# Memory projections of a two-layer decoder step: fp32 matmuls replaced by three fp32r passes of high and low parts

### What is the reference?

```python
def rmsnorm(x, g):
    xf = x.astype(jnp.float32)
    y = xf * lax.rsqrt(jnp.mean(xf * xf, -1, keepdims=True) + EPS)
    return (y * g.astype(jnp.float32)).astype(x.dtype)

def mem_kv(mem, g, w):                  # mem (1, 256, 1024), g (1024,), w (1024, 1024)
    b = mem.shape[0]
    return (rmsnorm(mem, g) @ w).reshape(b, MEM_LEN, X_HEADS, X_HEAD_DIM)
...
    mem_k_prompt = jnp.stack([mem_kv(mem_prompt, norm_mem[l], xa_wk[l]) for l in range(DEPTH)])
    mem_v_prompt = jnp.stack([mem_kv(mem_prompt, norm_mem[l], xa_wv[l]) for l in range(DEPTH)])
```

### What does the change do?

All eight groups join `SPLIT`. The memory tokens are kept once, without the norm vector, as a high part (ACT, from PSUM) and a low part (DVE). The norm vector of the layer is multiplied into the weights, as the scale of ACT's high part and as the scalar of DVE's low part, so each of these is two instructions of 512 columns instead of one of 1024. `project_kv` runs three fp32r passes for each 128 x 128 x 512 product. The making of the parts (`kv_hi`, `kv_lo`) is put at fixed places in the two engines' streams, and a slot of the block ring comes free when the low part has been made. ACT no longer makes parts of later weights in `tile` before the last group of the memory.

```diff
@@ -65,6 +65,7 @@
 
 
 SPLIT = {"out0", "xo0", "down", "out1", "xo1", "q0", "q1", "f", "q", "i", "g"} | {f"{kind}{i}" for kind in ("gate", "up") for i in range(6)}
+SPLIT |= {f"kv{g}" for g in range(8)}
 SPLIT_NORMS = {2: "q0", 4: "gate0", 6: "f", 8: "q1"}
 PARTS, _made = {}, 0
 for _name, _n in (("out0", 2 * DC), ("q0", DC), ("xo0", DC), ("gate0", DC), ("down", FC), ("f", DC), ("out1", DC), ("q1", DC), ("xo1", DC)):
@@ -85,6 +86,7 @@
         hid_hi_, hid_lo_ = parts_at("hid_hi", RING * BLK, FC * T), parts_at("hid_lo", RING * BLK + FC * T, FC * T)
         z_hi_, z_lo_ = parts_at("z_hi", RING * BLK + 10368, DC * T), parts_at("z_lo", RING * BLK + 4224, 7 * T)
         z_lo7_ = parts_at("z_lo7", PERS + 3 * 2112, T)
+        mem_hi_ = parts_at("mem_hi", PERS + 2 * 2112, DC * MEM)
 
         ar = ctx.enter_context(nc.sbuf_tensor("arena", [P, ARENA], F32))
         wr_ = ctx.enter_context(nc.sbuf_tensor("weight_parts", [P, QRING, 2, QF], F32R))
@@ -183,7 +185,7 @@
         rsg = split(at(PERS + 2 * 2112, 2 * T), 2)
         mem_in = at(PERS + 2 * 2112, 2048).rearrange("p (m n) -> p m n", m=2)
         mem_sq = at(SC + 16580, D)
-        MG = [split(at(PERS + o_ * 2112, 2048), DC) for o_ in (3, 2)]
+        mem_hi, mem_lo = split(mem_hi_[:, :], DC), split(xr_[:, 0:DC * MEM], DC)
         kv_tile = at(SC + 6336, 1024).rearrange("p (m n) -> p m n", m=2)
         v_sq = split(at(SC + 12996, 2112), DC)
         ysum = split(at(SC + 24392, 64), DC)
@@ -444,12 +446,22 @@
 
 
             goal = needed(n)
+            if goal <= 4 * len(KV):
+                return range(made, made)
             while goal < min(needed(n) + lead, len(quarters)):
                 old = quarters[goal][0] - RING
                 if old >= 0 and blocks[old][4] is not None and blocks[old][4] > n:
                     break
                 goal += 1
             return range(made, max(made, goal))
+
+        def kv_gain(q):
+
+            g_ = next((g for g in range(8) if n_of(f"kv{g}") == quarters[q][4]), None)
+            if g_ is None:
+                return None
+            c = 4 * (quarters[q][0] - kv_last[g_] + 1) + 2 * quarters[q][1]
+            return [gain(MEM_G, KV[g_][0], c + k) for k in range(2)]
 
         def quarter_of(q):
 
@@ -855,16 +867,24 @@
 
             def project_kv(g, half):
 
-                w = next_block()
-                for m in range(2):
-                    b = take(n_of(f"kv{g}", m)) if half == 0 else bank(n_of(f"kv{g}", m))
-                    for k in range(KB):
-                        last = mm(b, MG[KV[g][0]][:, KB * half + k, m * P:(m + 1) * P], w[:, k, :],
-                                  start=(half == 0 and k == 0), stop=(half == 1 and k == KB - 1))
-                    if half:
-                        last.then_inc(tile_done, 1)
-                    elif m:
-                        last.then_inc(part_used, 1)
+                for k0 in (KB * half, KB * half + 2):
+                    q = at_quarter[0]
+                    at_quarter[0] += 1
+                    pe.wait_ge(lo_made, q + 1)
+                    _, hi, lo = quarter_of(q)
+                    for m in range(2):
+                        b = take(n_of(f"kv{g}", m)) if k0 == 0 else bank(n_of(f"kv{g}", m))
+                        for k in range(2):
+                            x_h, x_l = (x[:, k0 + k, m * P:(m + 1) * P] for x in (mem_hi, mem_lo))
+                            part = slice(k * SL, (k + 1) * SL)
+                            mm(b, x_h, hi[:, part], start=(k0 + k == 0), stop=False)
+                            mm(b, x_h, lo[:, part], start=False, stop=False)
+                            last = mm(b, x_l, hi[:, part], start=False, stop=(k0 + k == DC - 1))
+                        if k0 == DC - 2:
+                            last.then_inc(tile_done, 1)
+                        elif m:
+                            last.then_inc(part_used, 1)
+                at_block[0] += 1
 
             def transposes(n, items):
 
@@ -947,7 +967,7 @@
             last.then_inc(tile_done, 1)
 
             pe.wait_ge(S("dt_by_act"), 3)
-            pe.wait_ge(S("mem_by_act"), 5)
+            pe.wait_ge(S("mem_lo_made"), 1)
             for j in range(2):
                 for i in range(2):
                     tr(ps[:, 5, (2 * j + i) * 16:(2 * j + i) * 16 + 16], dtr[i][:, j * P:(j + 1) * P], ident[0:16, 0:16])
@@ -1424,7 +1444,12 @@
                         sem, value = quarters[q - QRING][3]
                         act.wait_ge(sem, value)
                     raw_q, hi, _ = quarter_of(q)
-                    f(hi, raw_q, ACT.Copy).then_inc(S("dense_hi_made"), 1)
+                    gains = kv_gain(q)
+                    if gains is None:
+                        f(hi, raw_q, ACT.Copy).then_inc(S("dense_hi_made"), 1)
+                    else:
+                        f(hi[:, 0:SL], raw_q[:, 0:SL], ACT.Copy, scale=gains[0])
+                        f(hi[:, SL:2 * SL], raw_q[:, SL:2 * SL], ACT.Copy, scale=gains[1]).then_inc(S("dense_hi_made"), 1)
                     hi_count[0] = q + 1
 
             def first_hi(name):
@@ -1495,9 +1520,8 @@
                         last = f(mem_in[:, m, :], mem_in[:, m, :], ACT.Copy, scale=mrs[:, m:m + 1])
                     last.then_inc(S("mem_by_act"), 1)
             act.wait_ge(S("mem_turned"), 1)
-            for l in range(2):
-                for c in range(DC):
-                    last = f(MG[l][:, c, :], ps[:, 4 + c // 2, (c % 2) * MEM:(c % 2 + 1) * MEM], ACT.Copy, scale=gain(MEM_G, l, c))
+            for c in range(DC):
+                last = f(mem_hi[:, c, :], ps[:, 4 + c // 2, (c % 2) * MEM:(c % 2 + 1) * MEM], ACT.Copy)
             last.then_inc(S("mem_by_act"), 1)
             act.wait_ge(S("dt_by_dve"), 1)
             f(dtr[3], dtr[3], ACT.Exp, scale=-1.0).then_inc(S("dt_by_act"), 1)
@@ -1543,12 +1567,19 @@
                     act.wait_ge(S("kv_stored"), 16 * g)
                 copies(f"kv{g}", [kv_tile[:, m, :] for m in range(2)])
 
+            def kv_hi(q):
+
+                make_hi([q, q + 1])
+
+            kv_hi(0)
             for i in range(6):
                 lmat(i)
+                kv_hi(2 * i + 2)
                 if i == 2 or i == 4:
                     kv_out(i // 2 - 1)
             kv_out(2)
             lmat(6)
+            kv_hi(14)
             kv_out(3)
             lmat(7)
             copies("sfT", [ssm_o[:, 4 * i:4 * i + 4, :].rearrange("p c n -> p (c n)") for i in range(2)])
@@ -1561,11 +1592,15 @@
 
             act.wait_ge(S("variance_done"), 1)
             f(rs, ps[:, 5, 0:T], ACT.Sqrt, bias=eps_c, scale=1.0 / D).then_inc(S("v_root"), 1)
-            kv_out(4)
-            kv_out(5)
+            kv_hi(16), kv_hi(18)
             for c in range(DC):
                 act.wait_ge(S("v_scaled"), c + 1)
                 f(V[:, c, :], V[:, c, :], ACT.Identity, bias=par[:, LNB + c:LNB + c + 1]).then_inc(S("v_normed"), 1)
+            kv_hi(20), kv_hi(22)
+            kv_out(4)
+            kv_hi(24), kv_hi(26)
+            kv_out(5)
+            kv_hi(28), kv_hi(30)
             kv_out(6)
             for i in range(4):
                 b = tile(n_of("vtm", i))
@@ -1781,7 +1816,15 @@
                 for q in qs:
                     raw_q, hi, lo = quarter_of(q)
                     dve.wait_ge(S("dense_hi_made"), q + 1)
-                    TT(lo, raw_q, hi.bitcast(F32), ALU.subtract).then_inc(lo_made, 1)
+                    gains = kv_gain(q)
+                    if gains is None:
+                        TT(lo, raw_q, hi.bitcast(F32), ALU.subtract).then_inc(lo_made, 1)
+                    else:
+                        for k in range(2):
+                            part = slice(k * SL, (k + 1) * SL)
+                            last = STT(out=lo[:, part], in0=raw_q[:, part], scalar=gains[k], in1=hi[:, part].bitcast(F32),
+                                       op0=ALU.mult, op1=ALU.subtract)
+                        last.then_inc(lo_made, 1)
                     lo_count[0] = q + 1
 
             def first_lo(name):
@@ -1871,6 +1914,11 @@
                 if c4 == 0:
                     dve.wait_ge(S("mem_by_act"), 3)
                     v.reciprocal(mrs[:, 0:2], mrs[:, 2:4]).then_inc(S("mem_rs_ready"), 1)
+            dve.wait_ge(S("mem_by_act"), 5)
+            for c in range(DC):
+                last = TT(mem_lo[:, c, :], ps[:, 4 + c // 2, (c % 2) * MEM:(c % 2 + 1) * MEM], mem_hi[:, c, :].bitcast(F32),
+                          ALU.subtract)
+            last.then_inc(S("mem_lo_made"), 1)
             tail = conv_tail.rearrange("p (c t) -> p c t", c=CC)
             v.tensor_copy(tail[:, :, 0:3], raw[:, :, TP:TP + 3])
             v.tensor_copy(tail[:, :, 3:11], raws[:, :, 3, :]).then_inc(S("tail_ready"), 1)
@@ -1951,10 +1999,18 @@
                 last.then_inc(S("y_ssd_used"), 1)
 
             dve.wait_ge(empty["a"], emptied(n_of("cb"))[1])
+            def kv_lo(q):
+
+                make_lo([q, q + 1])
+
             weigh(0)
```

(15 more changed lines are left out.)

### What does the profiler show before the change?

How to read it: one execution, slowest core, us unless ns; L and a number is a source line. 1 busy time by engine, 2 the same in 40 slices (tenths; PEclk the granted TensorE clock), 3 DMA queues, 4 the chain that set the end, 5 groups by cost and what they waited for, 6 DMA issues and landing times.

```text
span 2178.4 us, 30071 instructions
## 1 busy us (share of the span) xinstructions
PE 2007.7 (92%) x10789; PEld 1648.4 (76%) x10789; DVE 1498.2 (69%) x2172; ACT 1218.9 (56%) x1609; POOL 143.4 (7%) x171
## 2 busy tenths in 40 slices
PE   7989998898799988978986999999999999999996
PEld 6774646774799988968565888888888888888875
DVE  2404644464466456556634999999999999999997
ACT  3331122432444445434223888888888888888875
POOL 2000311002000000121100000000000000000110
PEclk9999997997899999979886999999999999999998
DMA  6334664646454634477525999999999999999993
GB/s 162 118 98 129 208 208 141 223 146 219 139 191 149 211 112 131 155 252 274 209 98 195 381 369 379 376 378 382 367 379 373 389 364 383 369 385 375 372 386 116
DMA packets 236095, 560.25 MB, mean 257 GB/s; under 512 B 10662, under 2 KB 13954, under 8 KB 236006
## 3 DMA queue, kind: packets, MB, share of 16 engines
q1 hardware_dynamic: 213422, 474.87, 61.4%
q0 software_dynamic: 22592, 84.26, 11.4%
HBM read 529.57 MB, written 29.62 MB: 257 GB/s over the span
## 4 chain that ended last, share of the span: by engine, by line
PE 81%; DVE 8%; DMA 5%; ACT 2%; issue 2%; POOL 0%; DVEq 0%; ACTq 0%; POOLq 0%
PE banks L1378 9%; PE banks L1380 9%; PE banks L1379 9%; PE banks L828 6%; PE banks L829 6%; PE banks L830 6%; PE banks L796 6%; PE banks L862 5%; PE banks L1371 5%; PE banks L1369 5%; PE banks L1370 5%; PE banks L882 2%; DVE weight_parts L1784 1%; DMA arena<-in_state_hgrn 1%; PE banks L1388 1%
## 5 line engine op out<-in xcount | busy, mean ns | idle before, releaser
L2400 DVE TENSOR_TENSOR weight_parts<-arena,weight_parts 128x1024 fp32r<-128x1024 f32 x672 | 805.4, 1231 | 63.3 <-ACT weight_parts L1733 32.6
L1733 ACT ACTIVATE weight_parts<-arena 128x1024 fp32r<-128x1024 f32 x672 | 700.9, 1061 | 145.7 <-PE banks L1380 92.0
L1378 PE MATMUL banks<-weight_parts,token_parts 128*128 128x512 f32 x896 | 356.3, 398 | 7.9 <-DVE weight_parts L2400 7.9
L828 PE MATMUL banks<-token_parts,weight_parts 128*128 128x264 f32 x992 | 299.8, 302 | 57.9 <-DVE token_parts L1828 22.7
L1380 PE MATMUL banks<-weight_parts,token_parts 128*128 128x512 f32 x896 | 350.1, 391 | 0.0
L1379 PE MATMUL banks<-weight_parts,token_parts 128*128 128x512 f32 x896 | 349.6, 390 | 0.0
L1427 ACT ACTIVATE weight_parts<-arena 128x1024 fp32r<-128x1024 f32 (+1 forms) x158 | 162.0, 1035 | 252.9 <-PE banks L830 154.7
L829 PE MATMUL banks<-token_parts,weight_parts 128*128 128x264 f32 x992 | 293.4, 296 | 0.0
L830 PE MATMUL banks<-token_parts,weight_parts 128*128 128x264 f32 x992 | 293.2, 296 | 0.0
L1784 DVE TENSOR_TENSOR weight_parts<-arena,weight_parts 128x1024 fp32r<-128x1024 f32 (+1 forms) x158 | 185.6, 1196 | 146.5 <-ACT weight_parts L1427 146.3
L828 PEld LDWEIGHTS banks<-token_parts,weight_parts 128*128 128x128 f32 x992 | 199.2, 201 | 64.9 <-issue 39.3
(11 more groups left out here) (451 smaller groups left out, 2391.9 us busy)
## 6 DMA issues: line engine op xcount, KB each, us to landing
arena<-in_moe_w_gate SPq DMA_DIRECT2D x112, 1024.0 KB, 7.7
arena<-in_moe_w_up SPq DMA_DIRECT2D x112, 1024.0 KB, 7.9
arena<-in_moe_w_down SPq DMA_DIRECT2D x112, 1024.0 KB, 7.4
arena<-in_ev_w_in SPq DMA_DIRECT2D x18, 1024.0 KB, 5.1
arena<-in_cache_mem_k POOLq DMA_DIRECT2D x16, 1024.0 KB, 5.5
arena<-in_cache_mem_v POOLq DMA_DIRECT2D x16, 1024.0 KB, 5.4
arena<-in_od_w_in SPq DMA_DIRECT2D x16, 1024.0 KB, 5.6
arena<-in_ffn_w_gate SPq DMA_DIRECT2D x10, 1024.0 KB, 5.1
```

Source lines behind the costliest of these rows:

```text
L828: mm(b[:, 0:T], hi[:, part], hi_x(c), start=(c == 0), stop=False)
L1378: mm(out, xh, hi[:, cols], start=(c == 0), stop=False)
L1733: f(wr_[:, q % QRING, 0, :], quarter(q), ACT.Copy).then_inc(S("hi_made"), 1)
L2400: TT(wr_[:, q % QRING, 1, :], quarter(q), wr_[:, q % QRING, 0, :].bitcast(F32), ALU.subtract) \
```

### What were the times without the change?

| | |
|---|---|
| time, median of 3 runs | 2175.64 us (2173.76 to 2179.91) |
| span of the profiled execution | 2178.4 us |
| TensorE (PE) busy | 2007.7 us, 92% of the span |
| VectorE (DVE) busy | 1498.2 us, 69% |
| ScalarE (ACT) busy | 1218.9 us, 56% |
| L862, matmuls of the memory projections, 256 instructions | 112.5 us busy, 162.0 to 337.2 us from the start |
| L1427, high part of one dense quarter (128 x 1024), ACT | 1035 ns each |
| L1784, low part of one dense quarter, DVE | 1196 ns each |
| granted TensorE clock, 160 to 340 us | 1.00 in every window of 20 us |

### What did the forecast say?

TensorE was to wait on VectorE's and ScalarE's in-order streams: first half's saving eaten, second half 18 us of waits against 13.7 us saved, clock 3 us, output parts about 1 us; sum about +8 us, 2184 us, range 2165 to 2195.

### Did it help?

Change in run time: +0.52%.

The changed kernel takes 2186.11 us (median of 6 runs, 2181.13 to 2191.85), the kernel before beside it 2174.72 us (6 runs, 2169.40 to 2179.91). The ratio is 1.0052, 95% interval 1.0036 to 1.0067: slower by half a per cent, some 11 us.

A forecast was written before the change was run, and what follows sets the result against it.

The forecast's parts named there:

- A block of weights falls from 6.87 to 5.15 us: Memory projections on TensorE: 24 fp32r passes a block take 5.15 us instead of 6.87; sixteen blocks give 27.5 us.
- VectorE needs 2.4 us for the low parts of a block: Memory projections: VectorE makes two low parts per block, 1.18 us each; ScalarE needs about as much.
- The first block starts 3.6 us late: Start of memory projections: VectorE is occupied until 164.6 us, so TensorE starts at about 165.8 instead of 162.2.
- Stalls among the SSD steps of 10 us: SSD stage: bank copies behind high parts and second chunk's weighing behind low parts stall 10 us.
- the 13.7 us that eight blocks save: SSD stage: TensorE's saving on eight blocks, 13.7 us, is eaten by the stalls with the late start.
- In the second layer's groups TensorE waits 18 us: Second half, from the fifth group: first block some 10 us later, further waits after it; 18 us against 13.7 saved.
- the scaling of v: Fifth group: its second block waits for VectorE's scaling, part of 6.4 us of reciprocal and scaling.
- low parts behind the last two sample states: Second half: these low parts in VectorE's stream stall TensorE again by about 2 us each.
- The clock may cost 3 us more: Second half: after TensorE's long idle stretch the granted clock falls, which may cost 3 us more.
- The output projection's first parts now come later: Output projection: its first parts now come after the squares, costing about 1 us.
- The way to a faster kernel: VectorE's sample states start early enough for TensorE to keep most of 27.5 us, ending near 2162 us; chance of faster 0.25.

### Why was the prediction right?

The forecast was slower, 2184 us by +8 us, with a chance of 0.45 as the likeliest of three outcomes, and the kernel became slower, 2186.11 us by +11.4 us (ratio 1.0052, interval 1.0036 to 1.0067). The main cause: the high and low parts stand at places in ScalarE's and VectorE's in-order streams where TensorE has to wait for them. It waited 29.0 us between 150 and 372 us, beside 8.6 us in the kernel before, and behind five of these eight waits its passes ran at the lower clock. Two runs show it. With the same instructions in another order (parts made before VectorE's sample states, bank copies ahead of later parts) the kernel took 2165.49 us, 0.9968 of the kernel before (0.9951 to 0.9985), with 13.3 us of waits. Without VectorE's low parts, TensorE's passes left as they are, it took 2166.06 us, 0.9969 (0.9956 to 0.9983).

That mechanism is the one forecast. Step by step, the forecast first:

- A block of weights falls from 6.87 to 5.15 us on TensorE, and sixteen blocks give 27.5 us: mis-sized. Passes of fp32r start 0.233 us apart at the upper clock where the passes inside an fp32 matmul took 0.215 us, so a block is 5.6 us and sixteen give 20.3 us at most. The trace of the kernel before had a nearer price: the fp32r passes of the same shape in its expert matmuls start 0.227 us apart, which makes 5.4 us a block.

```profile
1400.04 0.39 PE L1378 MATMUL banks<-weight_parts,token_parts 128*128 128x512 f32 x1
1400.27 0.39 PE L1379 MATMUL banks<-weight_parts,token_parts 128*128 128x512 f32 x1
```

- VectorE needs 2.4 us for the low parts of a block: they took 2.73 us, and 5.13 us once beside an instruction of GpSimd.
- The first block starts 3.6 us late, since VectorE is occupied: right, TensorE waited 3.7 us there.
- Stalls among the SSD steps of 10 us, with the late start, eat the 13.7 us that eight blocks save: the waits besides the late start were 6.1 us (0.8 and 2.3 for banks behind ScalarE's high parts, 0.9 and 2.0 for low parts), less than forecast. But the saving was 10.2 us, and the clock fell twice: the first twelve passes took 5.3 instead of 2.8 us, and the states and the three passes behind them 4.35 instead of 2.4 us. The stretch came out 4.8 us longer, not even (2.3 us longer in another trace with the same code there).
- In the second layer's groups TensorE waits 18 us: 19.2 us by the trace, right in sum. The first was 13.1, not 10 us. The block behind it did not wait for the scaling of v. The waits put down to low parts behind the last two sample states, 4.2 and 1.9 us, were for PSUM banks: ScalarE's copies stood behind high parts, which waited for weights (7.3 and 3.5 us).

```profile
315.72 0.72 ACT L1451 ACTIVATE weight_parts<-arena 128x512 fp32r<-128x512 f32 x1 [7.30 <-DMA arena<-in_xa_wv]
320.82 1.05 ACT L1475 ACTIVATE arena<-banks 128x512 f32<-128x512 f32 x2
321.54 0.77 PE L880 MATMUL banks<-weight_parts,mem_hi 128*128 128x512 f32 x1 [4.21 <-ACT arena L1475]
```

- The clock may cost 3 us more in these groups: about 5.4 us, an estimate from 11 passes at 0.427 us after each of two waits and six after a third, each 0.194 us over the upper clock's.
- The output projection's first parts now come later, about 1 us: wrong in sign. From the transposes of the v rows to the sums behind the gate matmuls the kernel became 5.8 us shorter (28.5 to 22.7), since TensorE's wait of 6.4 us for ScalarE's copy of the last rows is gone. ScalarE no longer converts three quarters of the output weights (2.95 us) ahead of that copy, and waited 3.0 instead of 6.8 us for the last store. Before, and changed:

```profile
345.22 2.95 ACT L1427 ACTIVATE weight_parts<-arena 128x1024 fp32r<-128x1024 f32 x3 [6.82 <-DMA out_mem_v<-arena]
356.61 1.06 ACT L1475 ACTIVATE arena<-banks 8x512 f32<-8x512 f32 x2 [3.05 <-DMA out_mem_v<-arena]
```

- The way to a faster kernel, that VectorE's sample states start early enough: they did not start earlier. TensorE reached u 2.6 us later.

So the mechanism was right, and that the sum came out 3.4 us off is in part luck. The saving was 7 us too large and the clock, about 10 us over both layers' groups, some 7 us too cheap. The end, 6.8 us better than forecast, 2.6 us less of the waits forecast and a load wait of 2.2 us that was gone hide most of that.

With three passes in the first layer's groups alone the kernel took 2179.78 us (1.0032 of before), in the second layer's alone 2186.97 us (1.0074). So the loss lies mainly behind u, where VectorE has the last sample states, the low parts and the scaling of v to do one after another (19.9 of 20 us busy at 280 to 300 us). The losses of the halves, some 6 and 13 us, add up to more than the whole's 11 us. From the last vmean sum to the sums behind the gate matmuls they do add up (3.4 to 6.1 and 7.6 to 10.3 us, beside 11.6 to 14.3), so the difference lies in the rest of the span, and its cause is open.

### What carries over to other kernels?

Work that is moved off a busy engine lands in the in-order streams of others, and its price is set by its place there: ask for each part which instruction stands ahead of it and when that one ends, not how busy the engine is on average (VectorE was busy 69%). When such a change loses, move the same instructions before giving it up; here the order alone was worth 18 to 21 us, more than the loss of 11.4 us. Take the price of a pass from passes of the same type and shape, where the trace has some. And take a second trace of the kernel before, since two traces of the same code differed by 4.5 us ahead of the change.

### What did the runs show of the hardware?

- Passes of fp32r with 512 columns started 0.233 us apart in the memory projections, where two passes of an fp32 matmul took 0.429 us. The Trainium skill ("TensorE: Matmul & The Clock Gate", "Back-to-back issue gap") gives N / 2.4 + 2.5 ns for a single matmul, 215.8 ns at 512; by this trace fp32 agrees with it and fp32r is 8% over it. For a sustained stream the same section gives about 131 ns at 512; the streams of 512 columns told of here take 215 to 233 ns a pass, and the measurement decides. Why fp32r takes longer is open.
- Four low parts took 5.13 us instead of 2.73 us at 286.8 us in the changed kernel, while GpSimd ran this:

```profile
288.09 1.92 POOL L611 TENSOR_TENSOR arena<-arena 128x1024 f32<-128x1024 f32 x1
```

  The 2.4 us more are GpSimd's 1.9 us and a little. In the reordered kernel four low parts took 5.24 us at 274.1 us, again beside such an instruction of 1.92 us. The Trainium skill ("SBUF — State Buffer", "SBUF: two separate sides") says that VectorE's instructions with two SBUF inputs and GpSimd's share a pair of ports as an exclusive lock; the trace agrees, with these numbers. No run here takes GpSimd's work away.
- After TensorE had idled 13.1, 4.2 or 3.7 us its passes started 0.427 us apart, the lower of its two clock levels (1.2 of 2.4 GHz). Behind waits of 2.3 and 1.9 us they ran at it too, behind one of 2.0 us they did not.
